# Weights of the first pass cast straight into SBUF, and the casts to HBM in the order of use

**Trace summary.** The page is one execution under the profiler, slowest core; times in us unless marked ns, Lnnn a source line. Parts: engine busy times, 40 slices in busy tenths (PEclk is TensorE's granted clock), DMA queues, the critical chain, the costliest instruction groups (busy, mean ns, idle before and its releaser), DMA issues.

```text
span 2828.1 us, 42097 instructions; the slowest of 8 cores (2807.4 to 2828.1 us)
## 1 busy us (share of the span) xinstructions
PE 2349.6 (83%) x11008; PEld 993.5 (35%) x11008; DVE 1786.7 (63%) x2499; ACT 1476.8 (52%) x2914; POOL 255.2 (9%) x506
## 2 busy tenths in 40 slices
PE   0442389999989998999899998998989989799796
PEld 0210144434433443344333442334423344233342
DVE  2542257876886787577865686456854478422786
ACT  0241126543665366725585357844578545787151
POOL 1110102211000100010000000010000010000100
PEclk9855699999989998999899998999989999899998
DMA  9999744445534553554355553654534445232542
GB/s 151 160 129 156 121 153 149 129 147 196 173 116 134 201 167 100 170 187 152 104 151 154 171 168 95 154 176 129 174 94 134 147 164 170 77 98 84 179 147 85
DMA packets 127151, 406.04 MB, mean 144 GB/s; under 512 B 15456, under 2 KB 22880, under 8 KB 126064
## 3 DMA queue, kind: packets, MB, share of 16 engines
q1 hardware_dynamic: 100448, 291.55, 34.4%
q0 software_dynamic: 22848, 104.25, 16.8%
q10 hardware_dynamic: 3632, 7.56, 1.1%
HBM read 386.95 MB, written 75.76 MB: 164 GB/s over the span
## 4 chain that ended last, share of the span: by engine, by line
PE 49%; DVE 21%; issue 12%; ACT 7%; DMA 5%; another core or an unknown queue 4%; POOL 1%; DVEq 1%; ACTq 0%; POOLq 0%; SPq 0%
PE ps L351 18%; PE ps L501 8%; PE ps L608 8%; DVE sb_cc L1101 8%; PE ps L521 7%; DVE sb_cc L1104 5%; ACT sb_pt L766 5%; PE ps L565 4%; PE ps L592 3%; DVE sb_rec L1029 2%; DMA sb_wslot<-wtb 2%; DMA sb_consts<-consts 2%; PE ps L363 1%; DVE sb_cn L945 1%
## 5 line engine op out<-in xcount | busy, mean ns | idle before, releaser
L766 ACT ACTIVATE sb_pt<-ps 128x512 bf16<-128x512 f32 (+3 forms) x1216 | 677.1, 562 | 129.3 <-PE ps L501 82.7
L592 PE MATMUL ps<-sb_hTh,sb_wslot 128*128 128x512 bf16 x2816 | 615.1, 379 | 1.6 <-DVE sb_hTh L1093 1.2
L608 PE MATMUL ps<-sb_wslot,sb_arena 128*128 128x512 bf16 x1408 | 504.9, 391 | 36.9 <-DVE sb_cc L1104 32.0
L1029 DVE RECIPROCAL sb_rec<-ps 64x512 f32<-64x512 f32 x64 | 215.0, 3359 | 388.1 <-PE ps L521 387.1
L351 PE MATMUL ps<-sb_hTx,sb_wslot 128*128 128x512 bf16 (+1 forms) x1664 | 409.9, 397 | 23.6 <-ACT sb_hTx L676 20.2
L592 PEld LDWEIGHTS ps<-sb_hTh,sb_wslot 128*128 128x128 bf16 x2816 | 273.9, 98 | 334.0 <-issue 11.7
L501 PE MATMUL ps<-sb_qa,sb_kslot 96*128 96x512 bf16 x896 | 350.7, 392 | 37.6 <-ACT sb_pt L766 23.9
L521 PE MATMUL ps<-sb_pt,sb_kslot 128*128 128x512 bf16 x896 | 345.9, 386 | 0.0
L811 ACT ACTIVATE sb_cc<-ps,sb_consts 128x512 f32<-128x512 f32 x352 | 272.4, 774 | 137.6 <-DVE sb_arena L1118 100.2
L1104 DVE SCALAR_TENSOR_TENSOR sb_cc<-ps,sb_consts,sb_cc 128x510 f32<-128x510 f32 x352 | 263.3, 748 | 38.0 <-DVE sb_cc L1101 1.8
L1101 DVE SCALAR_TENSOR_TENSOR sb_cc<-ps,sb_consts,sb_cc 128x511 f32<-128x511 f32 x352 | 262.7, 746 | 31.7 <-ACT sb_cc L811 31.3
(11 more groups left out here) (154 smaller groups left out, 2259.1 us busy)
## 6 DMA issues: line engine op xcount, KB each, us to landing
sb_wslot<-wtb SPq DMA_DIRECT2D x432, 512.0 KB, 4.0
wtb<-wts POOLq DMA_DIRECT2D x54, 512.0 KB, 50.6
sb_kslot<-kvv SPq DMA_DIRECT2D x96, 256.0 KB, 4.6
sb_kslot<-kvk SPq DMA_DIRECT2D x96, 192.0 KB, 3.8
out<-sb_htm POOLq DMA_DIRECT2D x32, 512.0 KB, 6.0
res<-sb_xr POOLq DMA_DIRECT2D x28, 512.0 KB, 4.8
sb_htm<-res POOLq DMA_DIRECT2D x28, 512.0 KB, 7.4
sb_xr<-x POOLq DMA_DIRECT2D x26, 512.0 KB, 7.0
```

The costliest lines, as they stand in the source:

```text
L592: ins = pe.matmul(ps[b][:, :], lhsT=wu[:, kc * 256 + br * 128:kc * 256 + (br + 1) * 128], rhs=hTh[:, kc * T:(kc + 1) * T], start=kc == 0, ...
L608: ins = pe.matmul(ps[b][:, :], lhsT=arena[:, kc * T + s * 128:kc * T + (s + 1) * 128], rhs=wd[kc // 4][:, (kc % 4) * 512:(kc % 4 + 1) * 51 ...
L766: act.activation(out=p[0:M, n0:Tt], in_=ps[2 + k % 2][0:M, n0:Tt], func=AF.Exp, scale=ATTN_SCALE).then_inc(*S.up("act_exped", sig))
L1029: dve.reciprocal(out=rec[0:64, 0:Tt], in_=o[64:128, 0:Tt]).then_inc(*S.up("dve_attn", ("rec", j, h)))
```

**Timings so far.**

- three timed runs: 2829.94, 2948.18, 3008.71 us
- profiled execution, its time: 2829.65 us
- span of its slowest core: 2828.1 us (all cores: 2807.4 to 2828.1)
- TensorE matmul busy: 2349.6 us (83%)
- VectorE busy: 1786.7 us (63%)
- ScalarE busy: 1476.8 us (52%)
- period(0) begins, merge(1) begins, period(1) begins: about 426, 614 and 701 us

**Task.**

```python
D_MODEL = 1024; BATCH = 8; SEQ = 4096; N_META = 16; D_FF = 2816; DEPTH = 1

def token_mixer(u, ...):
    z = u @ w_in
    v_pool, c_q, c_kv, k_rope, g_logit = jnp.split(z, SPLIT_POINTS, axis=-1)
    y_pool = multiscale_pool(v_pool, pool_w, pool_scale) @ p_pool
    y_mla = mla_attention(c_q, c_kv, k_rope, q_norm_g, w_uq, kv_norm_g, w_uk, w_uv, cos, sin) @ p_mla
    g = jax.nn.sigmoid(g_logit + b_gate).reshape(B, L, N_BRANCH, D_MODEL)
    merged = g[:, :, 0] * y_pool + g[:, :, 1] * y_mla
    return merged @ w_out

def reference(...):
    h = layer_norm(concatenate([meta, x], axis=1), ln_in_g, ln_in_b)
    t = token_mixer(h, ...)
    h = layer_norm(ALPHA * h + t, ln1_g[0], ln1_b[0])
    f = conv_ffn(h, w_ffn_up[0], ffn_conv_w[0], ffn_conv_b[0], w_ffn_down[0])
    h = layer_norm(ALPHA * h + f, ln2_g[0], ln2_b[0])
    return h[:, N_META:]
```

**Patch.**

- The first 24 loads of units into slots (all of front1, front2 and merge of tile 0) are now issued by GpSimd and cast on the way from the float32 `wts` into the slot; they no longer read `wtb`. The first six wait until the x rows of tile 0 are in.
- All 58 units are still cast once to `wtb`, in the order `CASTS`: 0 to 4, 24 to 27, 5 to 7, 28 to 57, then 8 to 23. 18 of them are issued one behind each of the direct loads 6 to 23, 22 one behind each up unit of period(0), 18 in that period's loop over the input norms of tile 2.
- SyncE loads the last four norm vectors only after the first norms of tile 0.
- VectorE does the input norms of tile 1 earlier: two before `key_rope(0)`, two before the `pool_sums`.

```diff
@@ -22,6 +22,8 @@
 NK = 3
 AHEAD = 2
 NP = 3
+NFIRST = 24
+CASTS = [0, 1, 2, 3, 4, 24, 25, 26, 27, 5, 6, 7] + list(range(28, 58)) + list(range(8, 24))
 
 
 U_INB, U_INC, U_INA = 0, 2, 3
@@ -304,6 +306,7 @@
         released = {"w": [], "kv": []}
         if table:
             wslot, wbegins, wfirst = assign_slots(table[1]["w"], table[2]["w"], NW)
+            left_by = {nxt: key for key, begun in wbegins.items() for nxt in begun}
             kslot, kbegins, kfirst = assign_slots(table[1]["kv"], table[2]["kv"], NK)
         ITEMS = {j: attn_items(j) for j in range(NT)}
         ORDER = {i: stage_order(i, NT) for i in range(NT)}
@@ -1171,22 +1174,22 @@
             x_norm(-1, 0)
             for s in range(4):
                 x_norm(0, s)
+            if NT > 1:
+                x_norm(1, 0)
+                x_norm(1, 1)
             key_rope(0)
             latent_norm(0)
             front2(0)
+            if NT > 1:
+                x_norm(1, 2)
+                x_norm(1, 3)
             for g in range(4):
                 pool_sums(-1, g)
                 pool_sums(0, g)
-            if NT > 1:
-                x_norm(1, 0)
-                x_norm(1, 1)
             for tok in attn_order(0):
                 if tok[0] == "value" and ITEMS[0][tok[1]][6]:
                     head_end(0, tok[1])
             meta_heads_end()
-            if NT > 1:
-                x_norm(1, 2)
-                x_norm(1, 3)
             merge(0)
             for i in range(NT):
                 if i + 1 < NT:
@@ -1204,11 +1207,25 @@
 
         def gpsimd_program(pool):
             def cast_weights(lo, hi):
-                for u in range(lo, hi):
-                    if u >= 10:
-                        pool.wait_ge(*S.at(("cast", u - 10)))
-                    n = UNIT_COLS.get(u, USZ)
-                    pool.dma_start(out=wtb_d[u, :, 0:n], in_=wts_d[u, :, 0:n]).then_inc(*S.dma(f"weights_cast{u % 10}", ("cast", u)))
+
+                for n in range(lo, hi):
+                    if n >= 10:
+                        pool.wait_ge(*S.at(("cast", CASTS[n - 10])))
+                    u = CASTS[n]
+                    cols = UNIT_COLS.get(u, USZ)
+                    pool.dma_start(out=wtb_d[u, :, 0:cols], in_=wts_d[u, :, 0:cols]).then_inc(
+                        *S.dma(f"weights_cast{n % 10}", ("cast", u)))
+
+            def load_first(n):
+
+                if not table:
+                    return
+                key = table[1]["w"][n]
+                cols, sl = UNIT_COLS.get(key[2], USZ), wslot[key]
+                if n >= NW:
+                    pool.wait_ge(*S.at(("used", left_by[key])))
+                pool.dma_start(out=wslots[sl][:, 0:cols], in_=wts_d[key[2], :, 0:cols]).then_inc(
+                    *S.dma(f"first_weights_in{sl}", ("landed", key)))
 
             def inverse_deviation(j, tag, s):
 
@@ -1283,40 +1300,49 @@
 
             pool.dma_start(out=ident[:], in_=ident_d).then_inc(*S.dma("ident_in", ("landed", "ident")))
             pool.dma_start(out=poolw[:], in_=poolw_d).then_inc(*S.dma("poolw_in", ("landed", "poolw")))
-            cast_weights(0, 10)
+            pool.wait_ge(*S.at(("xin", 0, 3)))
+            for n in range(NW):
+                load_first(n)
             pool.wait_ge(*S.at(("half", 1)))
             inverse_deviation(-1, "in", 0)
             for s in range(4):
                 inverse_deviation(0, "in", s)
-            cast_weights(10, 34)
             if NT > 1:
                 input_norm(1, 0)
                 input_norm(1, 1)
-            cast_weights(34, 46)
-            if NT > 1:
-                store_keys(0)
                 load_x(1, 2)
                 load_x(1, 3)
+            for n in range(NW, 11):
+                load_first(n)
+                cast_weights(n - NW, n - NW + 1)
+            if NT > 1:
                 input_norm(1, 2)
                 input_norm(1, 3)
-            cast_weights(46, 58)
-            mixer_norm(-1)
-            mixer_norm(0)
             if NT > 2:
                 load_x(2, 0)
                 load_x(2, 1)
+            for n in range(11, NFIRST):
+                load_first(n)
+                cast_weights(n - NW, n - NW + 1)
+                if n == 12 and NT > 1:
+                    store_keys(0)
+            mixer_norm(-1)
+            mixer_norm(0)
             for i in range(NT):
                 if i == 0:
                     for jc in range(NFC):
                         halo_sums(0, jc, jc + 1)
+                        cast_weights(18 + jc, 19 + jc)
                         if jc == 10 and NT > 1:
                             store_keys(1)
                 elif i + 1 < NT:
                     store_keys(i + 1)
                 if i + 1 < NT:
                     halo_sums(i + 1, 0, NFC)
-                if i + 2 < NT:
-                    for s in range(4):
+                for s in range(4):
+                    if i == 0:
+                        cast_weights(40 + 5 * s, min(45 + 5 * s, NUNITS))
+                    if i + 2 < NT:
                         input_norm(i + 2, s)
                         if s in (1, 2):
                             load_x(i + 2, s + 1)
@@ -1366,12 +1392,11 @@
             load_norm(0)
             if table is None:
                 return
-            for key in wfirst:
-                load_weights(key)
+            sp.wait_ge(*S.at(("hb", "in", 0, 3)))
             load_norm(1)
             load_norm(2)
             for key in table[3]:
-                begins = kbegins[key] if key[1] == "kv" else wbegins[key]
+                begins = kbegins[key] if key[1] == "kv" else [nxt for nxt in wbegins[key] if nxt not in table[1]["w"][:NFIRST]]
                 for nxt in begins:
                     sp.wait_ge(*S.at(("used", key)))
                     if key[1] == "kv":
```

**After the run.** The edit saved 0.98% of the run time.

The changed kernel is slightly faster: 2805.26 us median of 8 runs (lowest 2800.76) against 2841.22 us for the kernel before (lowest 2829.94). The ratio is 0.9902, with a 95% interval of 0.9878 to 0.9927, so about 28 us. The profiled execution after took 2820.3 us, its slowest core (core 0) 2818.8 us. The median core of each die, 2819.3 and 2823.0 us before against 2800.2 and 2797.5 us after, shows the gain better than this one slowest core does.

What follows compares the result with a forecast made beforehand. The prediction took the kernel as bound by DMA until period(0) begins at about 426 us. Period(0) 97 us earlier, less 32 lost later, nets 65 us: 2829 - 65 = 2764 us, range 2715 to 2808.

Steps and rivals of the forecast that it cites:

- About 40 casts, 200 us of DMA, now fall into period(0) and merge(1): In period(0) and merge(1): about 40 casts add 200 us of DMA where the DMA share was 0.43.
- I take 32 us for that: Loss from period(0) on, for the casts moved there and tile 2's x rows queued behind casts: 32 us.
- x rows behind casts: Tile 2's x rows queue behind up to ten casts, 50 us instead of 7, VectorE waiting for them in order.
- The constants land first, saving 32: At the start: x and the constants land before the casts, in an estimated 15 us instead of 47.6, saving 32.
- The start was forecast to gain 97 us: Everything ahead of period(0): it begins about 97 us earlier than its 426 us.
- 25 saved less 24 given back: Before tile 0's attention: the 33.7 us weight wait nearly goes, saving 25; VectorE's earlier norms and pool sums cost about 24.
- That last term: In merge(0): 35 of 99.5 us of waits stay, as ten load-and-cast pairs take 100 us against 65 of computing; 64 saved.

**Why the prediction was wrong.**

The forecast was 2764 us (2715 to 2808), a gain of 65 us or over 2%. The kernel took 2805.26 us, just inside that range, but the gain is 28 us or 1%, less than half of what was named. The direction was right, and the start gained even more than forecast; what it cost later was put far too low. The main cause is the price of the casts (float32 weights rewritten as bfloat16 in HBM) that the change moves into period(0), the FFN of tile 0. Its first part is the up-projection (the up phase), its second the down-projection (the down phase); merge(1), the output projection of tile 1, follows. With the 22 casts of the up phase and the 16 casts for the later merges both left out, and all loads kept, the kernel took 2696.6 us instead of 2805.26. These 109 us are given back of the 138 us that the start gained in the mean of the eight cores (142.5 us on the slowest core, to which the stretches below belong).

- "About 40 casts, 200 us of DMA, now fall into period(0) and merge(1)": the amount was about right. 38 of them measured 172 us of DMA time, 4.5 us each where 5 were forecast.
- "I take 32 us for that" is the step that failed. The measured loss is 112 us in the mean of the eight cores. On the slowest core it is 124 us: the up phase 61 us longer, the down phase 61 us, merge(1) 2 us. The sum that was missing: period(0) was 186 us long before, at a DMA share of 0.47 to 0.49, so it had about 97 us of idle DMA time, and 40 casts at 4.5 us bring 180 us. 83 us don't fit and have to lengthen it; most of the other 39 of its 122 us more is DMA time that still lay idle in it (0.13 x 165.1 + 0.09 x 143.1 = 34 us).
- Of these 122 us, 13 us are TensorE's own busy time at a lower mean granted clock (0.82 and 0.75 instead of 0.98 and 0.90). It is no cause of its own: without both groups of casts the up phase was back at 0.98 and 103.8 us.
- x rows behind casts were forecast at 50 us instead of 7, with VectorE waiting. On the chain of waits one took 22.2 us to store and the next 35.4 us to load, in series, and VectorE waited 24.7 us. What TensorE itself waited for in the down phase was past keys and values, 55.2 us, which the prediction did not name. And none of this is a cost to be added to the amount. With those 16 casts moved behind the x rows the down phase went from 143 to 80 us and the next merge from 91 to 167 us, and the kernel got 0.4% (by the ratios) to 0.8% (by the medians) slower. The order chose the place of the wait.
- "The constants land first, saving 32": in the changed kernel the first projections do begin 35 us earlier (x after 12.8 us, where the constants had taken 47.6). Putting x first does not give that by itself. With only x put ahead of the casts the kernel took 1.0004 of the time before (0.9976 to 1.0031): the casts simply came later.
- The start was forecast to gain 97 us and gained 142.5. The steps read from the two chains of waits: the first projections began 35 us earlier (at 51.1 instead of 86.5 us) where 32 were forecast; from the first projections to tile 0's attention 38 us instead of about 1 (25 saved less 24 given back), as a second wait of 20.1 us for weights also vanished and VectorE's norms and pool sums, 28 us in place, cost less than the waits they replaced; from there through merge(0) 69 us instead of 64. That last term was sized well: merge(0), whose loads are cast on the way into the slot and alternate with casts to HBM, took about as long as before, 100 against 97 us, while the 59 us wait ahead of it and the norms of tile 1 there (13 us) went.
- What the prediction counted only within merge(0) is work that the change adds: the first 24 units are read twice as float32, 12 MB more HBM reads. DMA time before merge(1) rose by 33 us in all.

The account on the slowest core: before merge(1) the changed kernel has 490 us of DMA work and 99 us of idle DMA time, the kernel before 457 and 152. The gain is the idle time put to use less the work added. That idle time can be turned into a gain was tested by moving 14 casts into stretches at a DMA share of 0.71 and 0.41. The ratio to before is then 0.9772 (0.9698 to 0.9847); the two runs behind it took 2774.62 and 2780.96 us, 24 to 31 us less than the changed kernel, and in the mean of the eight cores period(1) began 31 us earlier, with nearly the same DMA time (545 against 541 us).

Left open: how much of the 99 us of idle DMA time can be used at all. In the run without the 22 casts the down phase still took 145 us at a DMA share of 0.84, so some 23 us of DMA time lay idle in it, and an order that puts the x rows ahead and starts the remaining casts without a pause was not tried.

**What to carry to other kernels.**

When a change moves transfers out of a DMA-bound stretch, price the stretch that receives them: its length times its idle DMA share is the most that it can take for nothing (97 us here, for 180 us of casts), and the rest comes back as waits. Pace a backlog by the DMA engines' idle time, not by the progress of compute: here casts tied one by one to weight loads and to units of the up-projection left the DMA engines 0.71 and 0.41 busy early and 0.87 and 0.91 later. A wait at the head of a chain in a stretch with full DMA engines is not a saving by itself: putting x first alone changed the time by 0.04%.

**What the runs showed of the hardware.**

- A plain 0.5 MB load on SyncE's queue, which waited for its cast hardly at all, took 20.4 us to land in the median while casts were in flight on GpSimd's queue, and 47.6 us at the longest on the chain of waits, against 3.6 to 4.0 us without them. The loads of past keys and values on the same queue took 39 and 46 us in the median instead of 3.3 and 3.8. A separate queue gave them no protection.
- A cast of 1 MB of float32 to 0.5 MB of bfloat16, HBM to HBM, cost 4.5 us of the 16 engines' time (172 us for 38). Ten in flight, before the change, landed after 50.6 us in the median, near ten times that (45 us).
